# Two transformer-like blocks on one core: the norms between the second output projection and its feed-forward rebuilt, the first twelve weight units of that feed-forward ordered by k, and new orders in the second block's projection prologue, the last feed-forward chunk and the last heads

### Which function is being tuned?

```python
def rmsnorm(x, g):
    y = x * lax.rsqrt(jnp.mean(x * x, axis=-1, keepdims=True) + RMS_EPS)
    return y * g
...
mix = jnp.concatenate([y_conv, y_rwkv], axis=-1) @ w_out
h = h + rmsnorm(mix, g_post_mix)
f = conv_glu(rmsnorm(h, g_pre_ffn), w_gate_up, conv_ffn, w_down)
h = h + rmsnorm(f, g_post_ffn)
```

### Which lines change?

Between the second output projection and its feed-forward, the square sums of the mix are folded by GpSimd only for the first twelve tiles; the last four tiles of squares go into the matmul with ones one by one. ScalarE multiplies the mix by its weight in place while the projection still runs, and loads the table of the root there. VectorE then multiplies by `rstd` and adds to `resid` four tiles at a time, where it was one tile at a time on VectorE and one at a time on GpSimd. The squares of the new `resid` are folded on VectorE to four tiles, and four matmuls with ones sum them, in the middle of the first units. The first twelve units of this feed-forward go by k: the three groups 0, 1 and 2 each take quarter k before quarter k+1 is needed, in three PSUM pairs; the fourth group follows.

In the second block's prologue the exponentials of the decay are made for tiles 0 and 1 first and for the other six later, with weight copies between them, and the sums over heads stand one unit earlier. In the last chunk of both feed-forwards the taps are spread over the down units two tiles at a time, and the product stands one unit later. The last heads' square sums stand one step earlier in the output projection, and a root's table load at the very end of the kernel stands behind the copies out of PSUM.

```diff
@@ -502,9 +502,15 @@
                         else:
                             load(u + d, d % 4, w[:, :, 256 * d:256 * d + 256])
 
-                ups(u, 0)
-                if by_rows:
-                    sp.wait_ge(*norm_at("n4", "add", 5))
+                if not by_rows:
+                    ups(u, 0)
+                else:
+                    for n in range(12):
+                        k, j = divmod(n, 3)
+                        c0 = (0, 256, DFF)[j]
+                        load(u + n, n % 4, w_up[k][:, :, c0:c0 + 256])
+                    load_group(u + 12, w_up, DFF + 256)
+                    sp.wait_ge(*norm_at("n4", "ss", 1))
                     sp.dma_start(g_rows, g_post_ffn_2.unsqueeze(0).to_broadcast([P, D])) \
                         .then_inc(S["g_rows_landed"], 16)
                 with sp.Fori(1, FCH) as i:
...
@@ -662,14 +658,25 @@
                 pool.tensor_tensor(heads(Z_B, q), heads(Z_B, q), M["kk_cur"][:], ALU.mult) \
                     .then_inc(S["b_made"], 1)
                 pool.wait_ge(S["b_made"], 2 * q + 1)
...
-            add_post(0, TC3, True)
-            pool.wait_ge(S["post"], KD)
+            sq = M["squares2"]
+            for j in range(1, 3):
+                pool.wait_ge(S["mix_sq"], j + 1)
+                if j > 1:
+                    pool.wait_ge(S["mix_add"], 1)
+                pool.tensor_tensor(sq[:, 0:4, 0:T3], sq[:, 0:4, 0:T3], sq[:, 4:8, 0:T3], ALU.add) \
+                    .then_inc(S["mix_add"], 1)
+            pool.wait_ge(S["mix_add"], 2)
+            pool.tensor_tensor(sq[:, 0:2, 0:T3], sq[:, 0:2, 0:T3], sq[:, 2:4, 0:T3], ALU.add) \
+                .then_inc(S["mix_add"], 1)
+            pool.wait_ge(S["mix_add"], 3)
+            pool.tensor_tensor(ss_part[:, 0:T3], sq[:, 0, 0:T3], sq[:, 1, 0:T3], ALU.add) \
+                .then_inc(S["mix_add"], 1)
+            pool.wait_ge(*norm_at("n4", "rstd", 1))
             pool.memset(f_rows, 0.0).then_inc(S["f_cleared"], 1)
 
...
@@ -935,17 +942,21 @@
                     hi_group(v)
 
                     wait_apart(S["evicted"], gp * i - (gp - 4) + g0)
-                    first_taps(i - 1)
+                    first_taps(i - 1, range(nt))
                     hi_group(v + 4)
                     silu(i - 1)
                     hi_group(v + 8)
                     product_hi(i - 1, v, M["ff_hi"])
                     hi_group(v + 12)
 
-                hi_group(u + 4)
-                rstd_root(norm, T1 + lead)
-                for j in range(2, 4):
-                    hi_group(u + 4 * j)
+                if lead:
+                    rstd_root(norm, T1 + lead)
+                    hi(u + 15, 3)
+                else:
+                    hi_group(u + 4)
+                    rstd_root(norm, T1)
...
@@ -957,8 +968,9 @@
 
                 hi_group(w)
                 act.wait_ge(S["evicted"], gp * i - (gp - 8) + g0)
-                first_taps(i)
+                first_taps(i, range(4))
                 hi(w + 4, 0)
+                first_taps(i, range(4, nt))
                 hi(w + 5, 1)
                 silu(i)
                 for k in range(2, 5):
@@ -977,13 +989,13 @@
 
             def rows_end(w, g):
 
-                act.activation(M["row_ss"][:, 0, 7:8], ones[:, 0:1], ACT.Sqrt) \
-                    .then_inc(S["row_root"], 1)
                 for n in range(8):
                     gg, tt = divmod(n, 2)
                     act.wait_ge(S["h_turned"], n + 1)
                     act.activation(M["out_rows"][:, tt, 512 * gg:512 * gg + 512],
                                    psum[:, 4 + n % 4], ACT.Copy).then_inc(S["h_copied"], 1)
+                act.activation(M["row_ss"][:, 0, 7:8], ones[:, 0:1], ACT.Sqrt) \
+                    .then_inc(S["row_root"], 1)
                 for n in range(8):
                     gg, tt = divmod(n, 2)
                     if n in (0, 2):
@@ -1036,20 +1048,31 @@
                 act.activation(scratch(q), scratch(q), ACT.Exp, scale=-0.5) \
...
+
+            def decay_exp(dst, src, t, sign):
+                act.activation(Z[:, dst, t], Z[:, src, t], ACT.Exp, scale=sign * DECAY) \
+                    .then_inc(S["decay_exp"], 1)
+
+            first, others = slice(0, 2), slice(2, RW)
             kk_square(0)
             act.wait_ge(S["decay_prev"], 1)
-            act.activation(Z[:, Z_A], Z[:, Z_A], ACT.Exp, scale=-DECAY) \
-                .then_inc(S["decay_exp"], 1)
-            act.activation(Z[:, Z_K], Z[:, Z_R], ACT.Exp, scale=DECAY) \
-                .then_inc(S["decay_exp"], 1)
-            act.activation(Z[:, Z_R], Z[:, Z_R], ACT.Exp, scale=-DECAY) \
-                .then_inc(S["decay_exp"], 1)
+            decay_exp(Z_A, Z_A, first, -1)
+            decay_exp(Z_K, Z_R, first, 1)
+            decay_exp(Z_R, Z_R, first, -1)
+            hi(uc, 0)
             kk_root(0)
+            hi(uc + 1, 1)
             act.dma_start(M["w_low"][:], g_up_2.rearrange("(a p) n -> p a n", p=P)) \
                 .then_inc(S["gup_landed"], 16)
-            uc = u + 20
-            uo = stream.unit0["out2"]
-            for n in range(BEFORE_LOOP):
+            act.wait_ge(S["decay_prev"], 2)
+            decay_exp(Z_A, Z_A, others, -1)
+            hi(uc + 2, 2)
+            decay_exp(Z_K, Z_R, others, 1)
+            hi(uc + 3, 3)
+            decay_exp(Z_R, Z_R, others, -1)
+            for n in range(4, BEFORE_LOOP):
                 hi(uc + n, n % 4)
 
             now = [0]
@@ -1146,8 +1169,11 @@
 
             act.wait_ge(S["cv_done"], 4)
             conv_hi(slice(4, 8))
-            hi_group(uo + 4)
+            hi(uo + 4, 0)
+            hi(uo + 5, 1)
             gn_square(3)
+            hi(uo + 6, 2)
+            hi(uo + 7, 3)
             act.wait_ge(S["gn_done"], 3)
             act.activation(act_hi[:, 8:14, TC3], Z[:, Z_A, 0:6, PAD + T0 - LEAD:RT], ACT.Copy) \
                 .then_inc(S["mix_hi"], 1)
@@ -1164,17 +1190,69 @@
             go = stream.group0["out2"]
             hi_group(uo + 16)
             for d in range(8):
-                for k in range(2):
-                    hi(uo + 20 + 2 * d + k, (2 * d + k) % 4)
-                if d % 2:
-                    act.wait_ge(S["evicted"], go + 9 + d)
-                    square("n3", M["mixed"], M["squares2"], d // 2, TC3)
+                hi(uo + 20 + 2 * d, 2 * d % 4)
+                if d < 7:
+                    hi(uo + 21 + 2 * d, (2 * d + 1) % 4)
+                if d == 1:
+                    act.activation(head_par[:, 3:4], ones[:, 0:1], ACT.Sqrt) \
+                        .then_inc(S["root_table"], 1)
+                mixed, sq, n = M["mixed"], M["squares2"], T3
+                if d % 2 == 0 and d < 6:
+                    continue
+                act.wait_ge(S["evicted"], go + 9 + d)
+                if d < 6:
+                    t = slice(2 * d - 2, 2 * d + 2)
+                    half = sq[:, 0:4, 0:n] if d == 1 else sq[:, 4:8, 0:n]
+                    if d == 5:
+                        act.wait_ge(S["mix_add"], 1)
+                else:
+                    t = slice(2 * d, 2 * d + 2)
+                    half = sq[:, 2 * d - 8:2 * d - 6, 0:n]
+                    act.wait_ge(S["mix_add"], 2)
+                act.activation(half, mixed[:, t, TC3], ACT.Square).then_inc(S["mix_sq"], 1)
+                if d == 7:
+                    hi(uo + 35, 3)
+                act.wait_ge(S["mix_sq"], (d + 1) // 2 if d < 6 else d - 2)
+                for k in range(t.start, t.stop):
+                    act.activation(mixed[:, k, TC3], mixed[:, k, TC3], ACT.Identity,
+                                   scale=col(c_postmix + k)).then_inc(S["mix_scaled"], 1)
 
             rstd_root("n3", T3)
-            act.wait_ge(*norm_at("n3", "add", 5))
-            for d in range(8):
-                act.wait_ge(S["post"], 2 * d + 2)
-                norm_tiles("n4", c_preffn, M["squares2"], d, TC3)
+            u = stream.unit0["ffn2"]
+
+            def tiles_hi(g):
+
+                act.wait_ge(S["post"], g + 1)
+                for k in range(4 * g, 4 * g + 4):
+                    act.activation(act_hi[:, k, TC3], resid[:, k, TC3], ACT.Identity,
+                                   scale=col(c_preffn + k)).then_inc(S["norm_hi"], 1)
+
+            def pre_square(j):
+
+                if j >= 2:
+                    act.wait_ge(S["pre_add"], j - 1)
+                half = M["squares2"][:, 0:4] if j == 0 else M["squares2"][:, 4:8]
+                if j == 0:
+                    act.wait_ge(*norm_at("n3", "ss", 1))
+                act.activation(half[:, :, 0:T3], resid[:, 4 * j:4 * j + 4, TC3], ACT.Square) \
+                    .then_inc(S["pre_sq"], 1)
+
+            tiles_hi(0)
+            tiles_hi(1)
+            hi(u + 4, 0)
+            pre_square(0)
+            pre_square(1)
+            hi(u + 5, 1)
+            tiles_hi(2)
+            hi(u + 6, 2)
+            hi(u + 7, 3)
+            tiles_hi(3)
+            hi(u + 8, 0)
+            pre_square(2)
+            hi(u + 9, 1)
```

(237 more changed lines are left out.)

5 lines of the change are left out of this document (removed).

### What did one profiled run look like?

The page is one execution under the profiler, slowest core; times in us unless marked ns, Lnnn a source line. Parts: engine busy times, 40 slices in busy tenths (PEclk is TensorE's granted clock), DMA queues, the critical chain, the costliest instruction groups (busy, mean ns, idle before and its releaser), DMA issues.

```text
span 2591.6 us, 60816 instructions
## 1 busy us (share of the span) xinstructions
PE 2501.5 (97%) x25627; PEld 2392.6 (92%) x25627; DVE 1666.6 (64%) x2145; ACT 1202.5 (46%) x1425; POOL 110.2 (4%) x101
## 2 busy tenths in 40 slices
PE   8999999999999999999899999987899999999998
PEld 8988999999999999999799988987899999999996
DVE  6766667666666666678565655455665666666666
ACT  5546544555445554445433333244444444444444
POOL 2000001000000000004000000003300000000000
PEclk9999999999999999999899999998999999999999
DMA  7545455655555555556333333344465555555553
GB/s 211 166 139 147 146 170 184 189 185 183 185 185 182 183 185 183 182 166 175 111 109 106 102 101 100 116 130 147 147 195 185 182 184 186 185 182 184 186 185 122
DMA packets 397816, 420.52 MB, mean 162 GB/s; under 512 B 15406, under 2 KB 372498, under 8 KB 397522
## 3 DMA queue, kind: packets, MB, share of 16 engines
q1 hardware_dynamic: 397170, 416.46, 51.8%
q10 hardware_dynamic: 496, 1.84, 0.2%
HBM read 416.14 MB, written 2.10 MB: 161 GB/s over the span
## 4 chain that ended last, share of the span: by engine, by line
PE 91%; DVE 5%; ACT 2%; issue 1%; POOL 1%; SPq 0%; DMA 0%; DVEq 0%; ACTq 0%; POOLq 0%
PE psum L2220 26%; PE psum L2221 24%; PE psum L2222 24%; PE psum L2236 3%; PE psum L2234 3%; PE psum L2235 3%; PE psum L2639 2%; DVE w_lo L1186 1%; ACT w_hi L684 1%; PE psum L2812 1%; DVE act_lo L1224 1%; DVE mixed L2189 0%; PE psum L2769 0%; PE psum L2843 0%; PE psum L2747 0%
## 5 line engine op out<-in xcount | busy, mean ns | idle before, releaser
L2220 PE MATMUL psum<-act_hi,w_hi 128*128 128x256 f32 (+3 forms) x4752 | 1370.0, 288 | 43.6 <-issue 12.7
L2221 PE MATMUL psum<-act_lo,w_hi 128*128 128x256 f32 (+3 forms) x4752 | 1343.6, 283 | 0.0
L2222 PE MATMUL psum<-act_hi,w_lo 128*128 128x256 f32 (+3 forms) x4752 | 1339.7, 282 | 0.0
L684 ACT ACTIVATE w_hi<-raw 128x1024 fp32r<-128x1024 f32 x788 | 830.1, 1058 | 1071.0 <-PE psum L2222 948.3
L1186 DVE TENSOR_TENSOR w_lo<-raw,w_hi 128x1024 fp32r<-128x1024 f32 x788 | 969.7, 1241 | 522.2 <-ACT w_hi L684 521.8
L2220 PEld LDWEIGHTS psum<-act_hi,w_hi 128*128 128x128 f32 x4752 | 899.2, 189 | 61.1 <-issue 22.1
L2221 PEld LDWEIGHTS psum<-act_lo,w_hi 128*128 128x128 f32 x4752 | 900.4, 189 | 3.6 <-issue 2.2
L2222 PEld LDWEIGHTS psum<-act_hi,w_lo 128*128 128x128 f32 x4752 | 900.5, 190 | 0.0
L2220 PE MATMUL psum<-ff_hi,w_hi 128*128 128x256 f32 x640 | 181.7, 284 | 8.4 <-DVE resid L1207 5.4
L2221 PE MATMUL psum<-ff_lo,w_hi 128*128 128x256 f32 x640 | 180.5, 282 | 0.0
L2222 PE MATMUL psum<-ff_hi,w_lo 128*128 128x256 f32 x640 | 180.4, 282 | 0.0
(11 more groups left out here) (381 smaller groups left out, 1918.7 us busy)
## 6 DMA issues: line engine op xcount, KB each, us to landing
raw<-in_w_in SPq DMA_DIRECT2D x188, 512.0 KB, 3.8
raw<-in_w_up SPq DMA_DIRECT2D x176, 512.0 KB, 3.6
raw<-in_w_down SPq DMA_DIRECT2D x176, 512.0 KB, 3.6
raw<-in_w_gate_up SPq DMA_DIRECT2D x176, 512.0 KB, 3.5
raw<-in_w_out SPq DMA_DIRECT2D x64, 512.0 KB, 3.5
x_rows<-in_x SPq DMA_DIRECT2D x8, 256.0 KB, 5.8
out_x<-out_rows SPq DMA_DIRECT2D x8, 256.0 KB, 2.2
raw<-in_w_in SPq DMA_DIRECT2D x4, 384.0 KB, 3.4
```

The costliest lines, as they stand in the source:

```text
L684: act.activation(w_hi[:, slot], raw[:, slot], ACT.Copy).then_inc(S["hi_done"], 1)
L2220: pe.matmul(out_, wh, xh, start=first and r == 0, stop=False)
L2221: pe.matmul(out_, wh, xl, start=False, stop=False)
L2222: mm = pe.matmul(out_, wl, xh, start=False, stop=last and r == RK - 1)
```

### How fast was the old version?

| what | before |
|---|---|
| time of the profiled execution | 2593.84 us |
| its span | 2591.6 us |
| TensorE busy (matmuls) | 2501.5 us, 97% |
| VectorE / ScalarE / GpSimd busy | 1666.6 / 1202.5 / 110.2 us |
| chain of work that ended last | TensorE 91%, VectorE 5%, ScalarE 2%, GpSimd 1%, issue 1% |
| TensorE busy in 1235 to 1245, 1245 to 1255, 1255 to 1265 us | 10.00, 0.79, 8.96 us, granted clock 1.00, 0.77, 0.72 |
| TensorE busy in 1710 to 1720, 1720 to 1730 us | 6.03, 9.61 us, granted clock 0.90, 0.76 |
| TensorE busy in 1790 to 1800, then each 10 us to 1840 us | 2.57, 0.09, 7.74, 5.12, 10.00 us, granted clock 0.83, 0.50, 0.82, 0.69, 0.80 |

### What was predicted before the run?

TensorE, busy 97% of the span, was taken to bound the kernel, so its waits and lower-clock time count. Savings of 17, 10, 5, about 2.5 and 1.5 us were summed to 36 us: 2558 us, range 2547 to 2571 (8 in 10).

### Faster or slower?

New time over old: 0.9878, so faster.

The changed kernel takes 2562.2 us (median of 4 runs, 2559.77 to 2563.97) against 2593.81 us: a ratio of 0.9878, 95% interval 0.9862 to 0.9893. That is 31.6 us less. The execution with the profile took 2559.77 us, the fastest of the four, so its trace shows a little more saved than the median does: 33.9 us of span.

A forecast was written before the change was run, and what follows sets the result against it.

The forecast's parts named there:

- The seam, 17 us forecast: Between second output projection and feed-forward: loss falls to 11 us idle, 2.3 low clock, 1.3 additional sum matmuls; saves 17 us.
- The step that TensorE starts 11 us behind the projection: Between second output projection and feed-forward: the rebuilt norm leaves TensorE idle for 11 us.
- The step that three groups at once give TensorE 8.6 us of work for every quarter: First feed-forward units after the projection: three groups give 8.6 us of matmuls per input quarter, enough to cover the next tiles.
- The prologue, 10 us forecast: Second block's prologue: TensorE's 10.3 us wait for one eviction falls to about 1, some clock recovered; 10 us saved.
- the clock that the forecast counted as recovered: Prologue: some lower-clock time recovered as the 10.3 us wait shrinks, counted within the 10 us saved.
- The last heads, 5 us forecast: Last heads: the 4.4 us wait goes, with its slow restart; 5 us saved.
- The last chunk, 2.5 us forecast: Last chunk of the first feed-forward: about 2.5 of 4.6 us saved, since the taps still outlast a unit.
- The table load at the end, 1.5 us forecast: End of the kernel: the final table load gives 1.5 us.
- The rival: By-k stretch and prologue: weights behind cross-engine waits, TensorE stalls, lower clock; 2602 us; chance of over 0.2% slower 0.02.

### Why was the prediction right, and where its terms were off?

The prediction was 2558 us, 2547 to 2571, by a sum of five savings of 36 us in all. Measured were 2562.2 us and 31.6 us. All terms but one were too large, so the sum had no help from errors that cancel.

**The main cause.** About half of the gain is the seam between the second output projection and the feed-forward: with its rebuilt norms and new order alone the kernel took 2578.3 us, 15.7 us less than before. Before, 38.2 us lay between the last matmul of the projection (1791.31 us) and the start of the fourth unit (1829.51 us), of which three units are 8.6 us. The norm is a serial chain that TensorE waits for; it became shorter in three places, and TensorE now starts the first unit 11.6 us behind the projection and does not wait again. The sum of squares no longer ends in three GpSimd steps: with the old sum put back the kernel took 2568.4 us, 6.2 us more. Behind the root, multiplication and addition run four tiles at a time on VectorE, and with the weighting a quarter of the input takes VectorE about 4 us, where before VectorE and GpSimd took 5.1 us in turn; the old multiplication took 0.95 us beside a running GpSimd addition and 0.48 us without one. And the squares for the next norm no longer stand in front of the last four tiles: before, a fold of 2.36 us on GpSimd and a square of 1.07 us on ScalarE came first, and TensorE waited 4.4 us before its fourth unit. The forecast did not name this third place. The sizes of the second and third rest on the waits and durations in the traces; no run changed either of them alone.

**The seam, 17 us forecast.** 15.7 us came. The step that TensorE starts 11 us behind the projection was good: 11.6 us measured. The difference fits a link that the forecast left out: VectorE makes one more weight unit, 1.23 us, before it takes the sum. The step that three groups at once give TensorE 8.6 us of work for every quarter, enough to cover the next tiles, is true, but it hardly matters. With the units back in the old order and the new norms kept, the kernel took 2563.0 us, 0.8 us more than with the whole change; quarters then come every 3.4 to 3.9 us, and a first unit at the lower clock hides most of the difference to 2.87 us. With the new order and the old norms it took 2595.05 us, nothing gained, since the fifth unit's weights came 9.4 us late.

**The prologue, 10 us forecast.** This is the term that was sized worst in microseconds: with its new orders alone the kernel took 2586.5 us, 7.4 us less. The forecast let the wait of 10.3 us fall to about 1; it fell to 3.5 us. The eviction that TensorE waits for stands behind a weight unit on VectorE, that behind a row of elementwise steps on VectorE (1240.70 to 1244.84 us), and those behind the logarithm and exponential of the root on ScalarE with a table load of 1.28 us each. The weight unit itself took 2.42 us instead of 1.23, as GpSimd's multiplication ran beside it. And the clock that the forecast counted as recovered fell all the same in three of the four traces with the new prologue. That of the whole change is the fourth: it saved 10.3 us up to the first matmul of the scan, which agrees with the forecast only because its clock happened to stay up. The traces before and after the whole change also show about 1 us given back inside the scan's loop. From the first to the last such matmul it took 391.0 to 391.4 us in four kernels with the old prologue and 391.3 to 392.5 us in four with the new one; whether the new order causes this stays open.

**The last heads, 5 us forecast.** The new order alone took 5.3 us off: the 4.4 us wait and part of the slow restart behind it.

**The last chunk, 2.5 us forecast.** About 1.0 us came, by the traces (no run changed it alone): from the sum of the norm before the first feed-forward to that behind it GpSimd idles 737.2 us in the kernels with the new last chunk and 738.3 us in the others. The wait of 4.6 us became one of 2.0 us with smaller ones beside it, 3.3 us against 5.4 together, and one of 0.5 us came new in the profiled run. The direction of the argument held: the taps still outlast a unit. What the forecast left out is the last chunk of the second feed-forward, where the same edit brought TensorE a new wait of 0.7 us.

**The table load at the end, 1.5 us forecast.** This step failed: 0.2 us came. TensorE's wait there went from 1.5 to 1.2 us. By the traces, the table load did leave the way of the copies out of PSUM, but the same change moved the last product one down unit later. ScalarE now takes the rounded copy of the product at 2517.30 us, and three weight copies behind it until 2521.1 us, and only then the first copy out of PSUM, though the transposes began at 2518.6 us and need those banks from the fifth group on. Before, the table load stood in that place; now the three copies do.

**The rival**, that interleaved orders of ScalarE and VectorE would put weights behind waits and make TensorE stall several times (2602 us), did not happen with the change as it is: once the first unit of the feed-forward has begun, TensorE shows no further wait in that stretch. It is what the by-k order met with the old norms.

**The median and the profiled run.** The three parts measured alone give 15.7 + 7.4 + 5.3 = 28.4 us. The traces add 1.0 us in the last chunk of the first feed-forward and 0.2 us at the end and take 0.7 us in that of the second, 28.9 us, and the whole gave 31.6 us. The difference of 2.7 us is within the intervals of the parts (the seam's alone is 4.4 us either way), so nothing shows that the parts help one another. The profiled run of the changed kernel shows 33.9 us; its clock stayed up through short waits where that of other kernels' profiled runs fell.

### What carries over to other kernels?

When one norm stands between two streams of matmuls, count the serial steps from the last matmul to the first ready tile and shorten those, before giving TensorE more independent work: here the chain was worth nearly 15 us and the order of the units about 1 us. Take the early tiles of a sum out while the producer still runs, so that only the last tiles' squares stand behind it; keep the next norm's squares behind the tiles that TensorE waits for; and try an elementwise chain on one engine with several tiles in an instruction, rather than handing tile by tile between VectorE and GpSimd. And when a piece is moved out of a critical place, look at what moves into that place by the same edit: a table load went, and three weight copies took its place.

### What did the runs show of the hardware?

The same wait can cost or not cost the clock. Behind a wait of 3.5 us of TensorE one run kept a granted clock of 1.00 and another, with the same wait in the same place, went to 0.58 in the next 4 us:

```profile
1244.00:1248.00 4.00, 0.52 (x5) 0.49 (x5) 4.00 (x4) 3.67 (x3) 1.75 (x1) 1.00 0.05 10
1248.00:1252.00 4.00, 4.00 (x23) 4.00 (x22) 3.96 (x7) 0.00 (x0) 0.00 (x0) 0.58 0.83 241
```

These rows are of the changed kernel with its feed-forward units back in the old order; the prologue is the same. The lower clock costs about 1.5 us each time in the prologue: the units behind the wait took 12.3 us in one kernel and 13.8 us in another with the same wait. There are three such places, two in the prologue and one in the last heads. They could explain the 2.4 us between the fastest run of the changed kernel and its median, but only the fastest has a trace, so this is not shown. The Trainium skill, "TensorE: Matmul & The Clock Gate", section "What's actually happening", states that the chip's watch on activity runs freely, so that the same kernel shows different numbers of slow matmuls at its start from run to run. These traces, in the middle of a kernel, fit that: 32 matmuls began in this stretch at a granted clock of 1.00 in the changed kernel, 23 at 0.58 here. Behind long waits the lower level was there each time: every trace has it behind the 8 to 10 us of the seam, where the first matmuls of the feed-forward come 0.21 us apart instead of 0.12.

VectorE's instructions lengthen beside GpSimd's: the multiplication of one tile took 0.95 us instead of 0.48 beside an addition, a weight unit in the prologue 2.42 us instead of 1.23 beside a multiplication, and one `act_lo` tile 2.30 us instead of 0.48 beside a fold of 2.37 us. In the last case VectorE's instruction began 0.35 us after GpSimd's and ended 0.28 us after it. GpSimd was busy for only 4% of the span before, and yet its few additions and folds stood in the longest stretch of the seam.
